# VectorE takes the maximum of the attention scores before the short convolution of the same step

## The edit

The maximum of the scores (with its scaling to the bias of the exponential) becomes a function; in the x1, v and x0 steps it is called ahead of the convolution, in the others where it stood. Of all x1, v and x0 steps those numbered 4 to 10 have an S.

```diff
+    def maximum(j):
+        dve.wait_ge(s.score_full, score.step())
+        c0 = 4 * (j % 2)
+        done(dve.tensor_reduce(b.small[:, 8:10], b.score.rearrange("p (h m) -> p h m", h=2), AX.X, ALU.max))
+        dve.tensor_scalar(b.small[:, c0:c0 + 2], b.small[:, 8:10], -HEAD_SCALE, None, ALU.mult).then_inc(s.nb_ready, 1)
+        dve.wait_ge(s.nb_ready, score.value())
+
...
             elif name in CONV_ROW:
+                for task, k in tasks(n):
+                    if task == "S":
+                        maximum(k)
                 row = CONV_ROW[name] + j
...
             for task, j in tasks(n):
-                if task == "S":
-                    dve.wait_ge(s.score_full, score.step())
-                    c0 = 4 * (j % 2)
-                    done(dve.tensor_reduce(b.small[:, 8:10], b.score.rearrange("p (h m) -> p h m", h=2), AX.X, ALU.max))
-                    dve.tensor_scalar(b.small[:, c0:c0 + 2], b.small[:, 8:10], -HEAD_SCALE, None, ALU.mult).then_inc(s.nb_ready, 1)
-                    dve.wait_ge(s.nb_ready, score.value())
+                if task == "S" and name not in CONV_ROW:
+                    maximum(j)
```

## What the kernel has to compute

```python
h = rms_norm(x, norm1_g[l])
cols = h @ w_in[l]
a = spatial_gating(gelu(cols[..., :c0]), ...)               # gate_u, gate_v
hb = hyena_branch(cols[..., c0:c1], conv_w, conv_b, ...)    # x0, x1, v
c = memory_attention(cols[..., c1:c2], rms_norm(mem, mem_norm_g[l]), w_kv[l])   # q
...
def hyena_branch(p, conv_w, conv_b, filt_k, bias):
    pp = pad(p, 1 row at each end)
    p = sum(conv_w[k] * pp[:, k:k + L] for k in range(3)) + conv_b     # the short convolution
    x0, x1, v = split(p, 3)
    u = x1 * v
    ...
def memory_attention(q, mem_n, w_kv):
    s = einsum('bshd,bmhd->bhsm', q, k) / sqrt(128)         # the scores
    pr = softmax(s, axis=-1)
    o = einsum('bhsm,bmhd->bshd', pr, v)
```

## Where the time went without the edit

| | |
|---|---|
| time, median of three | 3427.06 us |
| the profiled execution | 3427.2 us, its span 3425.5 us |
| TensorE busy | 3115.0 us (91%) |
| VectorE busy | 1844.5 us (54%) |
| ScalarE busy | 1351.0 us (39%) |
| TensorE busy from 600 to 700 us | 93.89 of 100 us, granted clock 1.00 |
| VectorE, ScalarE in the same stretch | 59.28 and 35.08 us |

### Profiler output for the unedited kernel

The page is one execution under the profiler, slowest core; times in us unless marked ns, Lnnn a source line. Parts: engine busy times, 40 slices in busy tenths (PEclk is TensorE's granted clock), DMA queues, the critical chain, the costliest instruction groups (busy, mean ns, idle before and its releaser), DMA issues.

```text
span 3425.5 us, 47740 instructions
## 1 busy us (share of the span) xinstructions
PE 3115.0 (91%) x16859; PEld 2530.7 (74%) x16860; DVE 1844.5 (54%) x2588; ACT 1351.0 (39%) x1930; POOL 284.9 (8%) x400
## 2 busy tenths in 40 slices
PE   5889999999477899999999998569999999999997
PEld 2577777777222688788888886269999999999996
DVE  7555656565133335334334335466666666666774
ACT  3633333333343323223323224224454444444654
POOL 2100000000001100000001001000010000001021
PEclk9999999999698899999999999779999999999998
DMA  5933333334696634434425326336666666767895
GB/s 186 368 106 107 119 104 117 112 109 130 185 278 238 219 99 132 164 94 159 142 93 177 125 92 218 136 109 202 202 206 212 214 198 202 212 208 247 294 303 183
DMA packets 163662, 599.55 MB, mean 175 GB/s; under 512 B 19007, under 2 KB 19647, under 8 KB 158703
## 3 DMA queue, kind: packets, MB, share of 16 engines
q1 hardware_dynamic: 115968, 406.29, 36.5%
q0 software_dynamic: 47568, 191.59, 17.1%
HBM read 495.04 MB, written 104.86 MB: 175 GB/s over the span
## 4 chain that ended last, share of the span: by engine, by line
PE 77%; DVE 9%; DMA 6%; issue 4%; ACT 3%; POOL 0%; POOLq 0%; SPq 0%; DVEq 0%; ACTq 0%
PE psum L916 23%; PE psum L918 23%; PE psum L917 23%; DMA fft_in<-a_u_scratch 2%; PE psum L1269 1%; PE psum L1231 1%; PE psum L957 1%; ACT w_hi L1306 1%; PE psum L1113 1%; DMA piece<-br_scratch 1%; DMA acc_scratch<-y_late,idx_late 1%; DVE xs L1715 1%; DMA acc_scratch<-y_t,idx_late 1%; PE psum L951 1%; DVE small L1813 1%
## 5 line engine op out<-in xcount | busy, mean ns | idle before, releaser
L1651 DVE TENSOR_TENSOR w_lo<-w_raw,w_hi 128x1024 fp32r<-128x1024 f32 x664 | 812.2, 1224 | 750.6 <-ACT w_hi L1306 733.2
L1306 ACT ACTIVATE w_hi<-w_raw 128x1024 fp32r<-128x1024 f32 x664 | 698.3, 1053 | 372.6 <-PE psum L918 348.1
L916 PE MATMUL psum<-xin_lo,w_hi 128*128 128x256 f32 x2048 | 582.4, 284 | 8.1 <-DVE w_lo L1651 6.5
L918 PE MATMUL psum<-xin_hi,w_lo 128*128 128x256 f32 x2048 | 581.5, 284 | 0.0
L916 PE MATMUL psum<-h_lo,w_hi 128*128 128x512 f32 x1408 | 562.4, 399 | 20.5 <-DVE w_lo L1651 6.2
L917 PE MATMUL psum<-xin_hi,w_hi 128*128 128x256 f32 x2048 | 579.2, 283 | 0.0
L917 PE MATMUL psum<-h_hi,w_hi 128*128 128x512 f32 x1408 | 558.6, 397 | 0.0
L918 PE MATMUL psum<-h_hi,w_lo 128*128 128x512 f32 x1408 | 558.2, 396 | 0.0
L916 PEld LDWEIGHTS psum<-xin_lo,w_hi 128*128 128x128 f32 x2048 | 388.8, 190 | 9.4 <-DVE w_lo L1651 6.7
L917 PEld LDWEIGHTS psum<-xin_hi,w_hi 128*128 128x128 f32 x2048 | 388.7, 190 | 0.6
L918 PEld LDWEIGHTS psum<-xin_hi,w_lo 128*128 128x128 f32 x2048 | 387.7, 189 | 0.0
(11 more groups left out here) (346 smaller groups left out, 4150.3 us busy)
## 6 DMA issues: line engine op xcount, KB each, us to landing
w_raw<-in_moe_blocks_dram SPq DMA_DIRECT2D x380, 512.0 KB, 4.1
w_raw<-in_p_blocks_dram SPq DMA_DIRECT2D x260, 512.0 KB, 3.5
piece<-br_scratch POOLq DMA_DIRECT2D x30, 512.0 KB, 6.0
hT_scratch<-h_stage POOLq DMA_DIRECT2D x5, 2048.0 KB, 13.1
piece<-hT_scratch POOLq DMA_DIRECT2D x20, 512.0 KB, 8.8
a_h_scratch<-ah_stage POOLq DMA_DIRECT2D x8, 1024.0 KB, 7.4
h_raw<-hT_scratch POOLq DMA_DIRECT2D x16, 512.0 KB, 6.6
a_u_scratch<-au_stage POOLq DMA_DIRECT2D x8, 1024.0 KB, 9.6
```

The costliest lines, as they stand in the source:

```text
L916: pe.matmul(o, a[0], c[1], start=first, stop=False)
L918: return pe.matmul(o, a[1], c[0], start=False, stop=last)
L1306: act.activation(b.whi[slot], b.raw[slot], ACT.Copy).then_inc(s.hi_ready, 1)
L1651: dve.tensor_tensor(b.wlo[slot], b.raw[slot], b.whi[slot].bitcast(F32), ALU.subtract).then_inc(s.w_ready, 1)
```

## On the chip

The kernel now needs 1.3% less time.

The changed kernel takes 3382.93 us, the median of four runs (3381.33 to 3387.89), against 3428.32 us before (four runs, 3424.4 to 3430.41). The ratio is 0.9871, with a 95% interval of 0.9854 to 0.9888: some 45 us, or 1.3%, faster. The profiled execution of the changed kernel took 3387.89 us, the slowest of the four, with a span of 3386.2 us.

What follows compares the result with a forecast made beforehand. In the score steps a ring of waits through ScalarE and VectorE, not TensorE, was taken to set the pace; removing 18.8 + 11 + 2 = about 32 us from 3427 gives 3395 us, range 3388 to 3410 us.

Steps and rivals of the forecast that it cites:

- The ring: Score steps: split, low part, convolution, maximum and exponential wait in a circle; VectorE's 2.04 us idle per step would go.
- The new wait for the scores: VectorE, ahead of the convolution: waiting for TensorE's scores costs nothing as long as VectorE keeps TensorE's pace.
- The strongest way to a slower time: Convolution and pt_lo delay second products by 0.7 us in 28 steps, old waits stay: 3447 us; slower given 0.02.
- The sum: TensorE's waits in the projections: 18.8 + 11 + 2 = about 32 us saved, giving 3395 us.
- waits for the exponential: TensorE's score products wait for the exponential that frees the only score bank; all 18.8 us would go.
- third term: Sequencing lost at each TensorE wait beyond the idle time shown: 0.19 us, sixteen times, rounded down to 2 us.
- waits of the products for pt_lo: TensorE's waits for the low half of the turned probabilities, 12.4 us; some 11 us would go.

## Looking back

### Why the gain was larger than predicted

**The main cause, outright.** (A step multiplies one block of weights; a chunk is 21 steps, and the stage of the projections has four chunks.) Before, the weight split of ScalarE stood behind its exponential, the exponential behind VectorE's maximum, the maximum behind VectorE's convolution, and VectorE's next step behind the split. That ring took 7.57 us for an x1 step and 8.29 us for a v step, with 2.04 us in which VectorE idled, where TensorE's work for such a step is 6.3 us. With the maximum ahead of the convolution, ScalarE works while VectorE convolves; VectorE's idle time for the split falls from 115.6 to 66.7 us in the stage, a chunk of the projections from 167.77 to 157.49 us, and the time from 3428.3 to 3382.9 us.

**The ring: right.** The forecast was that the 2.04 us of idle time go and that TensorE sets the pace again, at 6.3 us a step. The scores now follow each other by 6.29 to 6.32 us in the steps that have no other task, where the kernel before took 7.84 and 7.57 us once VectorE had fallen behind. That the cause is the ring, not the late maximum alone, was shown by leaving the maximum in its old place and moving ScalarE's split ahead of its wait instead: 3383.0 us, the same time, though ScalarE still waited 3.01 us for a maximum. In the other direction, holding ScalarE until the convolution was over, with the maximum early, made a chunk 1.40 us longer (the time was 3388.6 us, 5.6 us more) and brought back waits of TensorE for pt_lo alone, the low half of the turned probabilities, which VectorE writes.

**The new wait for the scores: right that it costs nothing.** VectorE now waits for TensorE's scores in front of the convolution. Waits in the changed kernel, 200 to 800 us (total us, times, longest us):

```profile
ACT prob L1422 <- DVE small L1759: 30.5, 32, 1.5
...
DVE small L1758 <- PE psum L918: 11.0, 20, 1.2
```

In the kernel before, the same stretch:

```profile
ACT prob L1422 <- DVE small L1814: 151.9, 32, 6.2
```

ScalarE waits 30.5 us for the maxima instead of 151.9. VectorE idles 11.0 us for scores over 20 times, each time because it is ahead of TensorE, and no wait of TensorE for VectorE's part of the attention is left. The strongest way to a slower time, a pt_lo that comes too late by 0.7 us in 28 steps, did not happen.

**The sum: the step that failed.** The forecast took 18.8 us for the waits for the exponential, 11 of the 12.4 us for pt_lo, and 2 us for what is lost around the waits: about 32 us, so 3395 us. Measured were 45 us. What failed is the size of this sum: its third term, what is lost around the waits, was 7.2 us and not 2, and a third kind of wait (2.7 us) and the stretches at half clock (3.0 us) were put at nothing. In parts, from the two profiles:

| part | forecast | measured |
|---|---|---|
| waits for the exponential | 18.8 us | 18.8 us |
| waits of the products for pt_lo | 11 us | 12.4 us |
| waits of the turns for pt_lo | not counted | 2.7 us |
| lost at each wait beyond the idle time shown | 2 us | 7.2 us |
| half clock after the longest waits | not counted | 3.0 us |
| start of the stage, not from the change | not counted | 0.8 us |
| sum | 32 us | 44.9 us |

The largest error is in the fourth row, which is what is left of the gain at full clock, 10.28 us a chunk, after the waits shown. A wait costs TensorE more than the idle time printed in front of the matmul. Timeline of TensorE in the kernel before:

```profile
396.25 0.39 PE L917 MATMUL psum<-h_hi,w_hi 128*128 128x512 f32 x1
396.49 0.40 PE L918 MATMUL psum<-h_hi,w_lo 128*128 128x512 f32 x1
398.24 0.38 PE L916 MATMUL psum<-k_lo,q_hi 128*128 128x256 f32 x1 [1.36 <-ACT prob L1422]
398.46 0.28 PE L917 MATMUL psum<-k_hi,q_hi 128*128 128x256 f32 x1
398.58 0.28 PE L918 MATMUL psum<-k_hi,q_lo 128*128 128x256 f32 x1
```

Matmuls of this kind start 0.24 us apart though each lasts 0.40, so the next could have started 0.16 us before the end that the wait is counted from; and the one after the wait lasts 0.38 us instead of 0.28, so its follower starts 0.22 us later and not 0.12. In the changed kernel, where the same product waits for nothing, it does start 0.24 us after the one before it, and its follower 0.11 us later:

```profile
389.78 0.40 PE L918 MATMUL psum<-h_hi,w_lo 128*128 128x512 f32 x1
390.02 0.28 PE L916 MATMUL psum<-k_lo,q_hi 128*128 128x256 f32 x1
390.13 0.27 PE L917 MATMUL psum<-k_hi,q_hi 128*128 128x256 f32 x1
```

That is 0.16 + 0.10 = 0.26 us for this wait. The lengths of the chunks give the same by another way: 10.28 us a chunk less 8.5 us of shown waits, over seven waits, is 0.26 us. In three other kernels it was 0.25 to 0.26 us: two waits in a chunk with ScalarE held until the convolution was over, three with the maximum early in the x1 steps alone (after 0.28 us were taken off for delays without a wait, else 0.34 us), four with it early in the v steps alone. The forecast had seen 0.19 us in one pair of scores, since the distance from the start of one first product to the start of the next leaves out the 0.10 us that falls behind the second. It applied the 0.19 us to sixteen waits and rounded down from 3.0; 0.26 us at all 28 waits is 7.2 us.

The third row was a wait at another line of TensorE (1036) for the same tile, 2.7 us; it stood in the same view as the other two, and was not added. The fifth was not thought of: in three profiles out of three of the kernel before, TensorE's granted clock fell to half (1.2 of 2.4 GHz) near the end of the 2.64 us wait for pt_lo in the first chunk and about 1.2 us after its end in the second, and stayed there for some 3.4 us. These two chunks are 169.22 and 169.36 us long, the third 167.77 us, so 3.0 us are lost in all. With the waits gone the clock stays at full from 200 to 800 us. The Trainium skill, TensorE: Matmul & The Clock Gate, in the part "What's actually happening", has it that the throttled clock is the default state and activity releases it; these traces agree so far as an idle time of 2.64 us lay at or shortly ahead of each fall. The same wait in the third and fourth chunks had no fall beside it; why stays open.

The row on the start of the stage is no gain of the change. At the stage's beginning TensorE's clock is at half for some 6.8 us in the first profile of the kernel before and 3.4 us in that of the changed kernel. All three profiles of the kernel before have the longer stretch, but so have three of the kernels with the maximum moved or ScalarE held; the shorter one is in the changed kernel and in the one with the split moved alone.

**The range.** The forecast was 3395 us, the range 3388 to 3410 us, and the time fell 5 us below it. The range left 15 us for a smaller gain and 7 us for a larger one, as if the idle times shown were nearly all that could come back; the terms left out all pointed the other way.

### What to carry to other kernels

Where an engine idles for the same time in every step, follow the waits round until they come back to it; then look for the piece of work in that ring that nothing in it needs, and move it out (here the convolution on VectorE, or as well the split on ScalarE, for the same 45 us). To size what a removed wait of TensorE is worth, compare a whole repeat of the pattern with and without the waits (here a chunk, 167.77 and 157.49 us), not the idle time printed in front of one matmul, and not a single pair of like matmuls either, which showed 0.19 of the 0.26 us. Then add up every line that waits for the same tile. The longest of such waits may cost clock as well: two of the four 2.64 us waits had half clock beside them, for 1.5 us each.

### What was not expected of the hardware

- A wait of TensorE costs 0.25 to 0.26 us on average beyond its idle time in the trace, in four kernels (in one of them after the correction of 0.28 us told above), with float32 matmuls of 256 and 512 columns and turns of 128 behind the waits.
- The granted clock fell to half at the 2.64 us waits that ended near 278 and 447 us, in three profiles of three, the second time only about 1.2 us after TensorE had started again, and did not at the same waits that ended near 616 and 784 us.
- Delays of 0.1 to 0.2 us in the distance of two scores (6.4 to 6.5 us for 6.3, with ScalarE's split moved alone and with the maximum early in the x1 steps alone) can have no idle time shown at all.
